# Where four conditioning units stand around the routing of a mixture-of-experts layer

**Profiler page.** One profiled execution on the slowest core, in us unless ns is written; L12 is line 12 of the kernel. 1 busy time (PEld: TensorE's weight loads), 2 busy tenths in 40 slices (PEclk: granted clock), 3 DMA queues, 4 the chain that ended last, 5 costly groups with the idle time before them and its releaser, 6 DMA issues.

```text
span 978.3 us, 15475 instructions
## 1 busy us (share of the span) xinstructions
PE 927.2 (95%) x5998; PEld 771.7 (79%) x5998; DVE 726.7 (74%) x1214; ACT 501.1 (51%) x716; POOL 39.4 (4%) x62
## 2 busy tenths in 40 slices
PE   3999999989999899999989999998899998999997
PEld 2897789767888678888869959996689876888876
DVE  3568799474855799789966788985578459997895
ACT  4243632375422567657755254318564247774772
POOL 1000000041000000000010000001300000000000
PEclk9999999999999999999999999999999969999999
DMA  9953456401655689949938416431143156994971
GB/s 373 381 200 134 176 212 243 188 1 50 240 190 211 257 331 353 363 165 342 366 141 321 176 44 236 195 130 44 44 143 117 44 215 267 351 365 169 347 263 65
DMA packets 29018, 206.73 MB, mean 211 GB/s; under 512 B 3408, under 2 KB 3440, under 8 KB 4240
## 3 DMA queue, kind: packets, MB, share of 16 engines
q1 hardware_dynamic: 28656, 204.81, 55.7%
q0 software_dynamic: 288, 0.92, 0.2%
HBM read 203.98 MB, written 1.74 MB: 210 GB/s over the span
## 4 chain that ended last, share of the span: by engine, by line
PE 80%; DVE 10%; ACT 5%; issue 3%; DMA 1%; DVEq 0%; SPq 0%; ACTq 0%
PE ps L866 58%; PE ps L853 6%; PE ps L877 4%; PE ps L1331 2%; PE ps L844 2%; PE ps L1154 1%; PE ps L1071 1%; DVE w_lo L728 1%; ACT w_hi L722 1%; DVE x L2358 1%; DVE w_lo L733 1%; ACT kT L1611 1%; DMA x<-x 1%; PE ps L1142 1%; PE ps L1426 1%
## 5 line engine op out<-in xcount | busy, mean ns | idle before, releaser
L733 DVE TENSOR_TENSOR w_lo<-ring,w_hi 128x2048 fp32r<-128x2048 f32 (+2 forms) x102 | 226.1, 2222 | 25.7 <-ACT w_hi L1717 25.1
L866 PE MATMUL ps<-h_hi,w_hi 128*128 128x384 f32 x576 | 198.1, 344 | 6.3 <-issue 2.4
L1717 ACT ACTIVATE w_hi<-ring 128x2048 fp32r<-128x2048 f32 x96 | 183.6, 1914 | 30.6 <-PE ps L866 30.3
L866 PE MATMUL ps<-h_hi,w_lo 128*128 128x384 f32 x576 | 193.5, 336 | 0.0
L866 PE MATMUL ps<-h_lo,w_hi 128*128 128x384 f32 x576 | 193.4, 336 | 0.0
L866 PEld LDWEIGHTS ps<-h_hi,w_hi 128*128 128x128 f32 x576 | 108.0, 188 | 20.8 <-issue 13.0
L728 DVE TENSOR_TENSOR w_lo<-ring,w_hi 128x2048 fp32r<-128x2048 f32 x41 | 93.6, 2288 | 33.5 <-ACT w_hi L722 33.5
L866 PEld LDWEIGHTS ps<-h_lo,w_hi 128*128 128x128 f32 x576 | 108.2, 188 | 0.0
L866 PEld LDWEIGHTS ps<-h_hi,w_lo 128*128 128x128 f32 x576 | 108.1, 188 | 0.0
L866 PE MATMUL ps<-w_hi,hg_hi 128*128 128x512 f32 x256 | 103.2, 403 | 4.3 <-DVE hg_lo L733 3.3
L1961 DVE SCALAR_TENSOR_TENSOR z<-u,par,z 128x399 f32<-128x399 f32 x180 | 104.6, 629 | 1.5
(11 more groups left out here) (269 smaller groups left out, 1408.9 us busy)
## 6 DMA issues: line engine op xcount, KB each, us to landing
ring<-wpre SPq DMA_DIRECT2D x96, 1024.0 KB, 6.9
ring<-wmoe SPq DMA_DIRECT2D x96, 1024.0 KB, 6.3
x<-x SPq DMA_DIRECT2D x1, 1536.0 KB, 7.6
x_out<-x SPq DMA_DIRECT2D x4, 384.0 KB, 2.4
par<-par_in POOLq DMA_DIRECT2D x2, 367.5 KB, 7.2
const<-const_in SPq DMA_DIRECT2D x1, 314.0 KB, 3.0
ckv_out<-ckvT POOLq DMA_DIRECT2D x2, 64.0 KB, 5.2
kr_out<-kr POOLq DMA_DIRECT2D x2, 16.0 KB, 5.6
```

The lines of the kernel that those rows point to most:

```text
L733: return nc.vector.tensor_tensor(out, whole, leading.bitcast(F32), ALU.subtract)
L866: m = mm(out, a, b, start=(start and i == 0 and j == 0), stop=(stop and i == n - 1 and j == 2))
L1717: af(w_hi[m % MOE_PLACES], slot(moe_slot(l, m)), ACT.Copy).then_inc(split_hi, 1)
```

**Starting point.**

| What | Value |
|---|---|
| Median of 3 runs | 977.42 us |
| Lowest and highest of them | 972.81 and 980.12 us |
| Profiled execution, its own time | 980.28 us |
| Profiled execution, span of the trace | 978.3 us |
| TensorE matmul busy | 927.2 us (95%) |
| TensorE weight load busy | 771.7 us (79%) |
| VectorE busy | 726.7 us (74%) |
| ScalarE busy | 501.1 us (51%) |
| TensorE share of the chain that ended last | 80% |

**Reference program.**

```python
def trunk_layer(x, c_vec, lp, ctx_cache, pos):
    shift1, scale1, gate1, shift2, scale2, gate2 = adaln(c_vec, lp['w_ada'], lp['b_ada'])
    ...
    x = x + gate1 * ((g_conv * conv_out + g_att * att) @ lp['w_out'])
    h2 = rms_norm(x, lp['norm2']) * (1 + scale2) + shift2
    x = x + gate2 * hier_moe(h2, lp['w_group'], lp['b_group'], lp['w_expert'], lp['b_expert'],
                             lp['w1'], lp['w3'], lp['w2'])
...
def hier_moe(h, w_group, b_group, w_expert, b_expert, w1, w3, w2):
    t = h.reshape(-1, d)
    g_logits = (t @ w_group + b_group).astype(jnp.float32)
    g_idx = jnp.argmax(g_logits, axis=-1)
    ...
    hid = jax.nn.silu(jnp.einsum('td,edf->tef', t, w1)) * jnp.einsum('td,edf->tef', t, w3)
    hid = hid * comb.astype(hid.dtype)[..., None]
    y = jnp.einsum('tef,efd->td', hid, w2)
```

**Change tried.** One late unit per layer moves from ahead of the rank, and one from behind it, to the place directly behind the last `wout` product. That place now holds three, the place ahead of the rank none, the place behind it one. TensorE's wait for `ada_finish` moves from ahead of the loop over expert pairs into the loop, behind the first two weight units of a pair and ahead of the product that gathers the routing weights, which writes other columns of the same PSUM bank.

```diff
@@ -1261,7 +1261,8 @@
                     behind_wout(c)
 
                 rest = [("late", n) for n in range(ADA_LATE, ADA_UNITS)]
-                ada(rest[0])
+                for e in rest[:3]:
+                    ada(e)
                 fold_rows()
                 out = begin("ss", 1)
 
@@ -1281,7 +1282,6 @@
                 m.then_inc(psum_full, 1)
                 for c in range(HROW_EARLY, KD):
                     turn_rows(c)
-                ada(rest[1])
                 out = begin("rank")
                 pe.wait_ge(onehot_ready, l + 1)
 
@@ -1291,7 +1291,7 @@
                     m = mm(out[:, (t + 1) * GROUPS:(TT + 1) * GROUPS], counting[:, 0:P],
                            oh_r[:, t:t + 1, :].broadcast_to([P, n, GROUPS]), start=False, stop=(t == TT - 1))
                 m.then_inc(psum_full, 1)
-                for e in rest[2:]:
+                for e in rest[3:]:
                     ada(e)
                 ada_columns(batches_before(l, "late") + 1)
                 assert not held
@@ -1302,7 +1302,6 @@
 
                 wait_taken(pe, l, "rank")
                 wait_taken(pe, l, "srow")
-                pe.wait_ge(adaT_taken, batches_before(l, "late") + 1)
                 settle(pe)
 
                 def gather_weights(i):
@@ -1433,6 +1432,8 @@
                     if leads:
 
                         pe.wait_ge(cw_ready, pe.snap(i + PAIRS))
+
+                        pe.wait_ge(adaT_taken, batches_before(l, "late") + 1)
                         gather_weights(i)
                     for e in range(PAIR_EXPERTS):
                         if e < PAIR_EXPERTS - 1:
```

**Effect.** About level: a run takes 0.30% more time than it did.

The changed kernel takes 980.98 us (median of 20 runs, 978.77 to 983.06); the kernel before took 978.93 us in the same comparison (median of 20 runs, 972.81 to 980.49). The ratio is 1.0030 with a 95% interval of 1.0018 to 1.0041, so the change costs 2.9 us (1.8 to 4.0); the two medians alone differ by 2.05 us. The time lies within 1% of before, as forecast, and on the slower side.

What follows compares the result with a forecast made beforehand. The chain of waits between TensorE and VectorE, not the sum of products, sets this stretch. First-layer loss of 1.4 to 1.8 us and up to 1.4 us back in the second sum to about +1 us: 978.3 us, within 972.5 to 983.0.

Steps and rivals of the forecast that it cites:

- Two units push the chain back by 2.0 us a layer: First layer, TensorE: two more late units ahead of the logits push logits, one-hot and rank back by some 2.0 us.
- Fewer units behind the rank bring nothing forward: Behind the rank: VectorE reached the late rows' copy without idling, so fewer units there do not bring it forward.
- The moved wait gives back 0.2 to 0.6 us: First layer: the moved wait ended 0.95 us of idle; 0.2 to 0.6 us return, as round count and loop entry remain.
- The first layer loses 1.4 to 1.8 us: First layer's sum: rank about 2.0 us later, less what the moved wait returns, a loss of 1.4 to 1.8 us.
- In the second layer up to 1.4 us come back, so that it loses nothing: Second layer: TensorE was 1.7 us late for the rank, so the later one-hot meets it; up to 1.4 us return behind.
- The strongest way to a slower end, a low clock through the gathers of both layers, would give 986 us: Longer idle before the rank leaves TensorE at a low granted clock through both layers' gathers, giving about 986 us.

**Why the prediction was right, and where its sum was off.**

The main cause of the 2.9 us: two more late units of 0.86 us each stand ahead of the logits on TensorE, so the whole chain of routing (logits, one-hot, rank, picking matrices, gather) starts 1.7 us later in each layer. The one-hot starts 8.31 and 8.32 us after the first late product instead of 6.59 and 6.58 us. With nothing but the logits delayed, by two groups of useless products of the same size, and every late unit and the wait left where they were, the second layer's stretch, from the first late unit's first product to the first expert's second up product, took 26.21 us, against 24.47 us for the old order at the same mean granted clock (0.93 of 2.4 GHz): there the delay passes through in full. That is one pair of traces; the whole kernel took 1.0017 times as long with the logits delayed (1.0000 to 1.0035), less than twice 1.74 us would make. The units moved without the wait made the kernel slower by a ratio of 1.0043 (1.0030 to 1.0056), the wait moved without the units did not (0.9989, 0.9974 to 1.0005).

The forecast was a time between 972.5 and 983.0 us and within 1% of before, and 980.98 us meets both. A range 10.5 us wide says little for the sum behind it, which came to 1 us where 2.9 us was measured. The steps, one by one:

**Two units push the chain back by 2.0 us a layer.** Right in kind, a little high: 1.72 us, since the logits start 2.72 us after the first product of three units in a row, and 1.00 us after that of one.

**Fewer units behind the rank bring nothing forward.** Right. VectorE again came to the copy of the late rows without idling, 1.74 us later than before. In the second layer of the trace before it did wait 1.73 us for the units there, but that was at the low clock. And with three units behind the rank it waited 3.36 and 2.23 us.

**The moved wait gives back 0.2 to 0.6 us.** Right behind the moved units: there the place sums, the first products of the loop, start 13.53 and 13.40 us after the first late product, and 13.91 and 14.02 us with the wait left in its old place, so 0.4 and 0.6 us come back, at the low clock. In the old order at the high clock next to nothing does: the first layer's stretch took 24.42 us with the wait moved and 24.51 us without. That reading the number of rounds and entering the loop fill what is left of the gap fits the order of the code; the trace of the change names no releaser for the 0.45 and 0.31 us of idle there.

**The first layer loses 1.4 to 1.8 us.** It lost 1.63 us (26.14 against 24.51) in the pair of traces, and 1.93 us (26.44) with the change in the first layer alone. The size is right, in part by luck: the two terms as measured, 1.7 us less 0.4, make 1.3 us, and the stretch ran at a mean clock of 0.80 instead of 0.93, which the sum left out.

**In the second layer up to 1.4 us come back, so that it loses nothing.** This step failed. The rank 1.7 us behind the one-hot was not the second layer's habit: in the profiled execution of the kernel before, TensorE's clock had fallen to the lower of its two levels (0.50 of 2.4 GHz, that is 1.2 GHz) some 3.7 us after the first late product and stayed there for about 17 us, which made the products ahead of the rank nearly twice as long (the late unit there 1.94 us instead of 1.07). In the traces of two other kernels with the old order in the second layer, the one with the wait alone moved and the one with the change in the first layer only, the rank begins 6.91 us after the first late product, as in the first layer, and waits 0.58 us for the one-hot. There the rank has no slack to give back: against those stretches, 22.94 and 24.47 us, the changed second layer took 26.45 us, 3.5 and 2.0 us more.

What took the place of that term, as far as the traces show, is an average over granted clocks. Six stretches with the old order (from the trace before, that with the wait alone, and those with the change in one layer) took 24.51, 29.05, 24.42, 22.94, 24.47 and 28.37 us, 25.6 on average: 22.9 to 24.5 where the clock fell late or never, 28.4 and 29.1 where it fell within 4 us. Six with the changed order (the change, the units alone, the change in one layer) took 26.14, 26.45, 27.45, 26.62, 26.44 and 26.34 us, 26.6 on average. The difference of 0.95 us, twice, is 1.9 us; the medians of 20 runs differ by 2.05 us, and the ratio gives 2.9 us (1.8 to 4.0). The forecast sum was 1 us. Six stretches are few: those of the old order spread so far that their average is uncertain by about 1 us (an estimate from their spread), as much as the difference itself, and some of either six have the wait moved and some not. So the agreement supports this account but does not prove it.

**The strongest way to a slower end, a low clock through the gathers of both layers, would give 986 us.** The low clock came: with the change both stretches ran at a mean clock of 0.80 and 0.81, that is 10 us at the low level in each. But it cost little: the 26.14 and 26.45 us of these stretches lie beside the 26.21 us of the delayed logits at 0.93. In part the moved wait may have paid for it: with the units moved and the wait in its old place the stretches took 27.45 and 26.62 us, at 0.75 and 0.81. TensorE also waits 1.18 and 1.58 us for the one-hot in that time and has only one unit behind the rank. With one unit ahead of the logits, none ahead of the rank and three behind it, a low clock cost more: the one-hot came on time, the three units took 5.35 us, and the kernel took 1.0037 times as long (1.0022 to 1.0052).

Nor was it the idle time ahead of the rank that brought the low clock. Ten traced stretches have that place empty. In eight of them the clock fell before TensorE came to it (in two of these by only 0.1 us), in the other two 0.2 and 0.5 us after. With a filler in that place, useless products of the size of one late unit, it fell all the same, 6.2 and 7.0 us after the first late product, against 6.5 and 7.5 us in the change.

Open is how the loss divides between the layers. With the change in the first layer alone the ratio was 1.0007 (0.9990 to 1.0025), in the second alone 0.9999 (0.9982 to 1.0017); their intervals allow anything from nothing to 2.4 and 1.7 us. Also open are why the clock falls when it does, and how much of the change's loss a steady clock would take away or add: the filler ahead of the rank did not keep the clock up, and it delayed the rank itself.

**What to carry to other kernels.**

Work that nobody waits for belongs in the time in which its engine waits for another, not ahead of the products that start the other engine's chain; price it by the moment at which that chain's first hand-over starts, here the one-hot, not by busy time. Before a wait in a trace is taken for the kernel's habit, look at the granted clock of that stretch: one execution at the low clock can show a bottleneck that the next one lacks. When times differ by less than their spread, measure each stretch from its own first instruction in several traces, and check that the rest of the span is the same.

**What the runs showed of the hardware.**

TensorE's granted clock can fall while the trace shows the engine busy throughout. In the second layer before, the first 3.88 us of the stretch hold 3.88 us of products, one late unit and then small ones (20 or 1 columns wide); the clock fell at their end (their mean is 0.98), and the next 16.70 us ran at 0.50:

```profile
782.82:786.70 3.88, 3.88 (x43) 3.30 (x42) 1.34 (x5) 2.02 (x4) 0.00 (x0) 0.98 0.12 15
786.70:803.40 16.70, 15.23 (x95) 10.74 (x96) 9.34 (x38) 5.68 (x8) 0.00 (x0) 0.50 0.68 253
```

A late unit's 16 records take 1.07 us at 1.00 and 1.94 us at 0.50. The Trainium skill, in the section "What's actually happening" of "TensorE: Matmul & The Clock Gate", lists two states of the clock, 1.2 and 2.4 GHz; the stretches traced here show these two alone, 0.50 and 1.00 of 2.4 GHz.

The same instructions do not always meet the same fall. In the six traced stretches with the old order it came 3 to 4 us after the first late product in two, only at about 13 us in three, and never in one. In the ten with the place ahead of the rank empty it came within 3.3 to 7.5 us each time. That the empty place is the reason is not shown: in eight of the ten the fall came first. In the stretch with one late unit ahead of the logits and three behind the rank, it came at 3.3 us, before any product of that stretch stood in another place than in the old order.
